# State-space layer: the samples' new states made in two halves, the product by sample moved, the last group's steps reordered

### What is the reference?

```python
# layer 2 of 4 (the layers are: recurrent, attention, state space, recurrent)
def ssd_mixer(x, conv_buf, h0, in_w, conv_w, conv_b, dt_bias, a_log, d_skip, norm_w, out_w):
    proj = x @ in_w
    z, xbc, dt_raw = ...                     # gate, features, time steps
    xbc, new_buf = causal_dwconv(xbc, conv_buf, conv_w, conv_b)
    xbc = jax.nn.silu(xbc)
    xh, bm, cm = ...                         # 8 groups, 4 heads of 64 each, state 128
    dt = jax.nn.softplus(dt_raw + dt_bias)
    y, h_last = ssd_scan(xh, dt, -jnp.exp(a_log), bm, cm, h0)
    y = y + d_skip[..., None] * xh
    y = rms_norm(y.reshape(bsz, t, SSD_INNER) * jax.nn.silu(z), norm_w)
    return y @ out_w, new_buf, h_last

# in ssd_scan: prompt in chunks of 128, samples in one chunk of 4 tokens
    y_diag = jnp.einsum('bcgls,bcgrls,bcsgrp->bclgrp', cb, lmat, xdt)
    states = jnp.einsum('bclgn,bcgrl,bclgrp->bcgrpn', bc, jnp.exp(cs[..., -1:] - cs), xdt)
    def step(h, inp):
        decay, st = inp
        return h * decay[..., None, None] + st, h
    h_last, h_prev = lax.scan(step, h0, ...)
    y_off = jnp.einsum('bclgn,bcgrpn,bcgrl->bclgrp', cc, h_prev, jnp.exp(cs))
```

### Which lines change?

The two matmuls of `new_states` for the first half of the heads move from slot 5 to the end of slot 4's work; the other two go ahead of the samples' outputs. On VectorE the product by sample (`bm`) leaves `decayed` and follows the first weights, with a semaphore of its own (`bm_ready`). In the last stage, ScalarE's copies of the high parts of the branch come later, and TensorE's sums for the normalisation (`ms_done`) and the transposes of the convolution's tails come behind column part 2.

```diff
--- before.py
+++ after.py
@@ -139,7 +139,7 @@
         c_ready o_squared b_head
         cum_ready block_rows c_params c_taps c_consts dt_raw adt_ready a_exp dec_in dt_made st_landed st_ready st_out hout_ready hp_out
         g_squared g_made g_ready g_high g_split acc_added ctails_turned ctails_read ctails_out y_in feat_ready 
-        ms_done c_rms c_x c_conv c_tanh dm_ready dm_exp row_ready xdd_ready h_first g_low
+        ms_done c_rms c_x c_conv c_tanh dm_ready dm_exp row_ready xdd_ready bm_ready h_first g_low
         cs_done cs_read0 cs_read1 cr_done cr_read0 cr_read1 cx_done cx_read0
         y_turned y_copied y_params y_made y_out""".split()
     k.sem = {}
@@ -1884,11 +1884,13 @@
                                    k.e[QB % 2][:, r, t:t + DT], start=False, stop=n == 3 and b == 1, skip_group_check=True)
         mm.then_inc(sem["cx_done"], 1)
 
-    def new_states(g):
-
-        for q in range(4):
+    def new_states(g, j):
+
+        if j == 0:
+            pe.wait_ge(sem["bm_ready"], g + 1)
+        for q in (2 * j, 2 * j + 1):
             c_may_fill(pe, k, "s" if q < 2 else "r", "state", g, q)
-        for q in range(4):
+        for q in (2 * j, 2 * j + 1):
             rows, j, half = slice(NS * q, NS * q + NS), q // 2, q % 2
             bank = "s" if q < 2 else "r"
             pe.matmul(c_out(k, bank, "state", g, q), k.xdd[rows, QB, j * P:j * P + P], k.bm[rows, 4 * half:4 * half + 4, :],
@@ -1920,8 +1922,8 @@
             old_states(u, 0)
             old_states(u, 1)
         if n == 5:
+            new_states(u, 1)
             sample_outputs(u)
-            new_states(u)
 
     def after(i, u, n, slots, units):
 
@@ -1950,6 +1952,7 @@
             if units:
                 old_states(u, 2)
                 old_states(u, 3)
+                new_states(u, 0)
         if slots and n == 5:
             tokens(i, 2)
             sample_tokens(i)
@@ -1984,17 +1987,20 @@
             column_part(0, 0, 0)
     column_part(1, 1, 0)
 
-    pe.wait_ge(sem["acc_added"], 2 * GROUPS)
-    pe.matmul(k.s[:, 0, :], k.ones_d[:], k.acc[:, 0:SEQ], start=True, stop=True)
-    pe.matmul(k.s[:, 1, 0:NS], k.ones_d[:], k.acc[:, SEQ:T], start=True, stop=True).then_inc(sem["ms_done"], 1)
-    for v in range(8):
-        t = pe.transpose(k.r[0:4 * HN, v // 4, (v % 4) * P:(v % 4) * P + P],
-                         k.ctails[:, 4 * v:4 * v + 4, :].rearrange("p i c -> p (i c)"), k.ident[:])
-    t.then_inc(sem["ctails_turned"], 1)
     pe.wait_ge(sem["g_split"], 2)
     for n, (m, half) in enumerate(c_out_slots()):
         if n >= 2:
             column_part(n, m, half)
+        if n == 2:
+            pe.wait_ge(sem["acc_added"], 2 * GROUPS)
+            pe.matmul(k.s[:, 0, :], k.ones_d[:], k.acc[:, 0:SEQ], start=True, stop=True)
+            pe.matmul(k.s[:, 1, 0:NS], k.ones_d[:], k.acc[:, SEQ:T], start=True, stop=True).then_inc(sem["ms_done"], 1)
+            for q in (2, 3):
+                c_was_read(pe, k, "r", "state", u, q)
+            for v in range(8):
+                t = pe.transpose(k.r[0:4 * HN, v // 4, (v % 4) * P:(v % 4) * P + P],
+                                 k.ctails[:, 4 * v:4 * v + 4, :].rearrange("p i c -> p (i c)"), k.ident[:])
+            t.then_inc(sem["ctails_turned"], 1)
         if n == 4:
             ln_shift(pe, k, 2)
     ln_tensor(pe, k, 2)
@@ -2132,10 +2138,6 @@
                     branch(u - 1)
                 if not slots:
                     split(49)
-                    act.wait_ge(sem["x_back"], 3)
-                    for lo in (0, 4):
-                        act.wait_ge(sem["g_ready"], lo + 4)
-                        high_parts(0, lo, lo + 4)
             elif n < 5:
                 if slots:
                     row(i, n - 1)
@@ -2144,6 +2146,10 @@
                     differences(u, n)
                     if n == 1:
                         first_state(u)
+                    if n in (1, 2) and not slots:
+                        act.wait_ge(sem["x_back"], 3)
+                        act.wait_ge(sem["g_ready"], 4 * n)
+                        high_parts(0, 4 * n - 4, 4 * n)
                     if n == 4:
                         prompt_state(u)
                 if slots and n == 3:
@@ -2159,9 +2165,6 @@
                 if units and n == 4:
                     old_states(u, 0)
                     old_states(u, 1)
-                    if not slots:
-                        act.wait_ge(sem["g_ready"], CT - 2)
-                        high_parts(1, 0, KT - 2)
             else:
                 if slots:
                     gate(i, 4)
@@ -2173,6 +2176,9 @@
                 if units:
                     old_states(u, 2)
                     old_states(u, 3)
+                    if not slots:
+                        act.wait_ge(sem["g_ready"], CT - 2)
+                        high_parts(1, 0, KT - 2)
 
     for i in range(GROUPS + 1):
         stage(i, i - 1, i < GROUPS, i > 0)
@@ -2326,9 +2332,12 @@
         c_was_read(dve, k, "r", "samples", g)
         heads = slice(HPG * g, HPG * g + HPG)
         dve.tensor_tensor(k.xdd[:].rearrange("p c (r q) -> p c r q", r=HPG), k.xtok[g % 2][:].rearrange("p c (r q) -> p c r q", r=HPG),
-                          k.dec[:, :, heads].unsqueeze(3).broadcast_to([P, CH, HPG, HD]), ALU.mult)
+                          k.dec[:, :, heads].unsqueeze(3).broadcast_to([P, CH, HPG, HD]), ALU.mult).then_inc(sem["xdd_ready"], 1)
+
+    def by_sample(g):
+
         dve.tensor_tensor(k.bm, k.btok[:, QB:CH, :].broadcast_to([P, NB, STATE]),
-                          k.blk[:, 0:NS:DT].unsqueeze(2).broadcast_to([P, NB, STATE]), ALU.mult).then_inc(sem["xdd_ready"], 1)
+                          k.blk[:, 0:NS:DT].unsqueeze(2).broadcast_to([P, NB, STATE]), ALU.mult).then_inc(sem["bm_ready"], 1)
 
     def finish(g):
 
@@ -2357,6 +2366,7 @@
                 if units:
                     decayed(u)
                     weights(u, 0)
+                    by_sample(u)
             elif n < 5:
                 if units:
                     differences(u, n)
```

### Where does the old version spend its time?

The page is one execution under the profiler, slowest core; times in us unless marked ns, Lnnn a source line. Parts: engine busy times, 40 slices in busy tenths (PEclk is TensorE's granted clock), DMA queues, the critical chain, the costliest instruction groups (busy, mean ns, idle before and its releaser), DMA issues.

```text
span 1630.4 us, 33454 instructions
## 1 busy us (share of the span) xinstructions
PE 1450.4 (89%) x12546; PEld 1313.7 (81%) x12546; DVE 1017.1 (62%) x2168; ACT 720.1 (44%) x1399; POOL 604.3 (37%) x722
## 2 busy tenths in 40 slices
PE   5999879999999997868899999999999789899985
PEld 4998878887777775748798889888988579799875
DVE  4467561455645655565767779778877554647756
ACT  1577242343433444332434546455454422267722
POOL 2565433222121220124433445435444454346631
PEclk7999989999999999989789999999999789899988
DMA  3222233566656656531222243324333233222221
GB/s 114 83 82 70 68 121 91 179 200 196 205 171 210 190 177 205 175 112 52 57 71 60 60 117 104 108 56 121 105 89 87 69 89 91 91 57 78 74 62 63
DMA packets 282536, 179.71 MB, mean 110 GB/s; under 512 B 18906, under 2 KB 280826, under 8 KB 282376
## 3 DMA queue, kind: packets, MB, share of 16 engines
q1 hardware_dynamic: 282376, 177.58, 36.5%
HBM read 160.67 MB, written 16.86 MB: 109 GB/s over the span
## 4 chain that ended last, share of the span: by engine, by line
PE 54%; DVE 27%; ACT 8%; issue 6%; POOL 2%; DMA 1%; SPq 1%; ACTq 0%; DVEq 0%; POOLq 0%
PE proj L197 7%; PE proj L1753 7%; PE proj_lo L1753 6%; PE proj_lo L197 6%; PE proj_lo L985 3%; PE proj L985 3%; DVE conv L2243 3%; PE r L996 2%; PE x L1080 2%; DVE rms L1419 2%; PE s L1008 1%; DVE m L2272 1%; POOL w_low L172 1%; DVE st L2342 1%; DVE m L2288 1%
## 5 line engine op out<-in xcount | busy, mean ns | idle before, releaser
L172 POOL TENSOR_TENSOR w_low<-w_raw,w_high 128x256 fp32r<-128x256 f32 x608 | 520.1, 886 | 905.9 <-ACT w_high L163 905.8
L163 ACT ACTIVATE w_high<-w_raw 128x1024 fp32r<-128x1024 f32 x152 | 160.4, 1055 | 139.6 <-PE proj_lo L1753 50.8
L1753 PE MATMUL proj<-xh,w_high 128*128 128x288 f32 x440 | 138.3, 314 | 0.0
L1753 PE MATMUL proj<-xh,w_low 128*128 128x288 f32 x440 | 132.9, 302 | 0.0
L1753 PE MATMUL proj<-xl,w_high 128*128 128x288 f32 x440 | 132.6, 301 | 0.0
L1753 PE MATMUL proj_lo<-xh,w_high 128*128 128x256 f32 x440 | 129.3, 294 | 0.0
L1753 PE MATMUL proj_lo<-xl,w_high 128*128 128x256 f32 x440 | 125.9, 286 | 0.0
L1753 PE MATMUL proj_lo<-xh,w_low 128*128 128x256 f32 x440 | 124.9, 284 | 0.0
L1753 PEld LDWEIGHTS proj_lo<-xh,w_high 128*128 128x128 f32 x440 | 85.2, 194 | 10.8 <-issue 10.8
L1753 PEld LDWEIGHTS proj<-xh,w_high 128*128 128x128 f32 x440 | 86.5, 197 | 2.4 <-issue 1.5
L1753 PEld LDWEIGHTS proj<-xh,w_low 128*128 128x128 f32 x440 | 86.4, 196 | 0.0
(11 more groups left out here) (477 smaller groups left out, 4390.8 us busy)
## 6 DMA issues: line engine op xcount, KB each, us to landing
k_pages<-in_cache_k SPq DMA_DIRECT2D x256, 128.0 KB, 2.4
v_pages<-in_cache_v SPq DMA_DIRECT2D x256, 128.0 KB, 2.3
w_raw<-in_c_in_w SPq DMA_DIRECT2D x48, 512.0 KB, 3.9
w_raw<-in_a_in_w SPq DMA_DIRECT2D x32, 512.0 KB, 3.9
w_raw<-in_b_in_w SPq DMA_DIRECT2D x32, 512.0 KB, 4.2
w_raw<-in_a_out_w SPq DMA_DIRECT2D x16, 512.0 KB, 3.9
st<-in_state_ssd_h SPq DMA_DIRECT2D x16, 512.0 KB, 4.8
out_ssd_h_sample<-st SPq DMA_DIRECT2D x16, 512.0 KB, 6.3
```

The costliest lines, as they stand in the source:

```text
L163: act.activation(k.wh[par][:], k.raw[par][:], ACT.Copy).then_inc(k.sem["w_hi"], 1)
L172: step = pool.tensor_tensor(k.wl[par][:, tiles, :], k.raw[par][:, tiles, :], k.wh[par][:, tiles, :], ALU.subtract)
L1753: mm = pe.matmul(out, w[par][:, i, :], x[:, i, cols], start=first and opens and i == 0 and n == 0, stop=last and i == KT - 1 and n == 2, s ...
```

### How fast was the old version?

| | |
|---|---|
| time, median of 3 runs | 1636.3 us (1635.24 to 1638.23) |
| profiled execution, span | 1630.4 us |
| TensorE matmul busy | 1450.4 us (89%) |
| VectorE busy | 1017.1 us (62%) |
| ScalarE busy | 720.1 us (44%) |
| GpSimd busy | 604.3 us (37%) |
| stretch 1188 to 1244 us (one stage): TensorE, VectorE, ScalarE busy; granted clock | 53.72, 45.09, 29.46 us; 1.00 |
| stretch 1244 to 1300 us (mostly the last unit): the same | 43.63, 30.75, 20.94 us; 0.79 |
| stretch 1300 to 1325 us (end of the last unit): the same | 18.07, 13.90, 10.23 us; 0.73 |

### Did it help?

Run time went up by 0.81%.

The changed kernel takes 1649.06 us (median of 7 runs, 1644.19 to 1657.43), the kernel before beside it 1636.3 us (7 runs, 1633.18 to 1640.17): a ratio of 1.0081, 95% interval 1.0056 to 1.0106. It is slower, by about 13 us. Its runs lie in two groups, three at 1644.2 to 1644.8 us (mean granted clock 0.936 to 0.944 of full) and four at 1649.1 to 1657.4 us (0.923 to 0.932), and the profile is of a run of the first group, 1644.23 us.

A forecast was written before the change was run, and what follows sets the result against it. The prediction took a loop of waits between TensorE and VectorE to bound full stages; 10 us lost over seven stages against 8 to 9 us gained in the last unit nearly cancelled, giving 1637.5 us, range 1629 to 1645.

The forecast's parts named there:

- Two steps of the prediction: Full stages: 1.5 us lost in each of six, about 1 us in the seventh; last unit: 8 to 9 us gained.
- The mechanism of the loss: Full stages: VectorE's 6.36 us wait mostly goes, but TensorE ends slot 0 1.6 to 1.9 us later, with hardly any slack.
- The strongest way to the other side: Full stages: VectorE catches up what TensorE loses, the loop holds its length, only the last unit counts: 1628 us.
- Both parts of the price: TensorE, full stages: about 1.1 us standing for the copy of tokens 1, and 0.6 to 0.8 us more for paired matmuls.
- The stage term: Full stages: 1.5 us of loss for each of six and about 1 us for the seventh, 10 us.
- The gain of the last unit: Last unit: later ScalarE copies, overlap of states and samples' outputs, and an earlier column part 2 gain 8 to 9 us.
- the split with its overlap: Last unit: the new states and the samples' outputs overlap, gaining 1 to 2 us.
- the later copies: Last unit: ScalarE's high-part copies no longer precede the exponentials (some 2 us) and the last old states (2.93 us).
- the moved sums: Last unit: column part 2 no longer waits 5.67 us for the squares; its late-split operand leaves about 2 us to win.
- the two parts: Whole kernel: 10 us lost in the stages and 8 to 9 us gained in the last unit nearly cancel.

### Why was the prediction wrong?

The prediction set a loss of 10 us in the full stages (1.5 us in each of six and 1 us in the seventh) against a gain of 8 to 9 us in the last unit and came to 1637.5 us; the kernel took 1649.06 us, 0.81% more than before. The main cause of the measured outcome is the split of the samples' new states: put alone into the kernel before it made it slower by 0.86%, and the changed kernel with the four matmuls put back together was 0.14% faster than the kernel before. That kernel keeps the moved product by sample and the reordered last steps, so they do not make the loss.

Two steps of the prediction failed, by about as much: the stages lost 15.0 us in place of 9, mostly because the low clock was not counted in them (4.7 of the 6 us more), and the last unit gave back 2.7 us, where 8 to 9 us less the seventh stage's 1 us had been forecast, because its reordered steps gained next to nothing together.

- **The mechanism of the loss was right, its size in part by luck.** Two paths part at the new states and meet at the next unit's first convolution: VectorE's, which adds the states and goes on, and TensorE's, through the rest of the stage's last weight tile and the first of the next. In a stage at full clock before, the chain ran over VectorE and its wait of 6.36 us, but TensorE's path was only about 0.6 us from setting the length. The split took from the first path and put 2.30 us on the second, and the stage went from 55.87 to 57.58 us: 1.71 us, for a forecast of about 1.5. The forecast had TensorE 1.6 to 1.9 us later with hardly any slack; it had both a little too small, and the two errors nearly cancel. The strongest way to the other side, that VectorE catches up what TensorE loses, held for those 0.6 us alone.
- **Both parts of the price were real.** TensorE stood 0.99 us for ScalarE's copy of tokens 1, which shares a bank with the early half; with that copy moved ahead of the rounding of weights, stages with a like clock were 0.94 us shorter and the kernel took 1.0039 times the time before, in place of 1.0081. Two pairs of 32-row matmuls took 1.13 and 1.06 us where all four side by side had taken about 1.1 us; with the two halves ahead of and behind the samples' outputs, without the wait, a stage at full clock was 0.47 us longer, the clock fell in five of six, and the kernel took 1.0034 times the time before. The Trainium skill, in "TensorE: Matmul & The Clock Gate", section "Why this matters for your kernels", says that matmuls of 32 rows in distinct row groups run concurrently and that a single one takes as long as one of 128 rows. The trace agrees with the first: four took about as long as a pair, 1.1 and 1.06 us; a single one was not run.
- **The stage term was too small, because the clock was left out of it.** Six stages were to lose 9 us and lost 15.0 us: 10.3 us by 1.71 us each, and 4.7 us where the granted clock fell from the samples' outputs on. Before, a fall cost 0.95 us in three stages; after, 1.5, 3.0, 1.5 and 1.5 us in four, 7.5 us for 2.9 us. Before, a fall put 1.52 us on TensorE's path, and 0.6 us of it were slack; with TensorE alone setting the length it counts in full. The second stage ran at 0.57 of the full clock for 8 us, and the low part of its last weight tile took 5.42 us for 24 matmuls that take 3.04 us at full clock. Why the clock falls in one stage and not in another the runs do not show; a fall does not need TensorE's standing for the copy, since with that wait removed it fell in all six.
- **The gain of the last unit was to be 8 to 9 us and was 2.7 us** (3.3 us counted from the unit's own begin). VectorE's new states did start 7.6 us sooner and column part 2 of the output projection 11.1 us sooner, 3.7 us of that because the sums and transposes that stood ahead of it were moved behind it. Then it was lost again. The high part of column part 2 ran at the low clock, 5.71 for 3.19 us. The sums, moved behind it, made the reciprocal late, and TensorE stood about 3 us before the low part of column part 3, which waits until column 0 is evacuated; the forecast had not followed that semaphore. The profiles of the other runs give each term: from 161.5 us the last unit went to 159.3 us with the split alone, to 156.2 us with ScalarE's later copies (and the moved product by sample) beside it, and to 158.8 us with the sums moved as well. So the split with its overlap gave 2.2 us, for 1 to 2 us forecast less 1 us in the seventh stage; the later copies gave 3.1 us for about 5; and the moved sums lost 2.6 us where 2 were to be won. With the four matmuls together, the reordered steps left the last unit at 161.3 us. These are single profiles, in which column part 0 alone varies by over 1 us with the clock (its high part took 4.1 to 5.5 us), and the 2.6 us do not show in the total time (1.0086 with the sums put back, 1.0081 without).

So the two parts did not cancel: 15.0 us lost and 2.7 us regained give 12.3 us, beside 12.1 us between the two profiles and 13 us between the medians.

### What carries over to other kernels?

A wait on the longest path is worth no more than the slack of the next path, here about 0.6 us for a wait of 6.36 us: find where the paths part and meet, measure how far the second is behind the first, and count what the change adds to it. Small matmuls that ran side by side here took as long in pairs (1.06 us) as all four together; put in two places they cost twice. When a consumer is moved ahead in a ring of two PSUM banks, look up who reads the result that it replaces and what stands ahead of that read; and when a producer is moved back, follow its semaphore to every wait behind it.

### What was not expected of the hardware?

The granted clock fell in stretches in which TensorE's records cover all of the time (8.00 of 8.00 us busy at 0.57 and 0.79 of the full clock). Each of these takes in the samples' outputs, 64 matmul records of 4 columns, or the end of them and the work just behind; but the same records stand in the stages where the clock held at 1.00, so they alone do not make it fall. In the kernel before it happened in every second stage, in the changed kernel in four of six, and with ScalarE's copy of tokens 1 moved ahead of the rounding of weights in all six, at 0.79 over the 8 us from the samples' outputs on. The granted clock is a mean over the stretch of two levels, 2.4 GHz and half of that: from 982.90 to 988.30 us, within the second stage of the changed kernel, it is 0.50. The Trainium skill, in "TensorE: Matmul & The Clock Gate", Part 1 (The HAM clock gate), says that the throttled level is the default and that activity releases it. Which activity that is no run here shows: the records are busy throughout.
